# One transpose for attention's 1/l with its exponentials behind the copies, and seven block products in place of eight in the output projection

## The chip, the cores and the metric

One NeuronCore of a Trainium2 chip runs the whole program. The metric is device microseconds from start to end of one execution; less is better. TensorE (PE in the profile, its weight loads PEld) multiplies, VectorE (DVE) and ScalarE (ACT) work elementwise, GpSimd (POOL) issues gathers, and SyncE (SP) issues most of the other transfers.

## What is computed

One layer of a hybrid decoder. Four token mixers work side by side on slices of one input projection, their gated outputs are set next to each other as `mixed`, and one output projection adds them to the input. All numbers are float32. The prompt has 2048 tokens, the decoded samples are 8 sequences of 4 tokens with 8192 tokens of paged history each.

```python
h = rmsnorm(x, norm_g)
z = h @ w_in                                  # 1024 -> all mixers' columns
s = q @ k.T * scale + c_q - c_k               # mixer A: attention, 4 heads x 64, causal
o_a = softmax(s) @ v                          # here: (exp(s - max) @ v) * 1/l
mixed = concat(o_a * silu(g_a), o_b * silu(g_b), o_c * silu(g_c), o_d * silu(g_d))
y = rmsnorm(x + mixed @ w_out, final_norm_g)  # w_out: 1024 x 1024
```

## The kernel before, in words

Each engine has its own program, written out by hand; semaphores order them, and on each engine the order in the code is the order on the chip. Stages follow one another: input projection, attention over the prompt, the RWKV mixer, sums for its norm, and the output projection with the second half of the samples' attention.

**Attention.** There are 32 items j, one for each block of 128 queries and each pair of heads (`ITEMS`). Item j has `blocks(j)` = j // 8 + 1 key blocks of up to 512 keys. TensorE makes scores (`scores`, line 1002), VectorE adds the decays and takes the row maximum (`row_max`, 1980 and 1986), ScalarE takes the exponentials (`soft`, 1573, shown under the helper's line 1462) and their row sum l, TensorE transposes the probabilities (`turn`, shown under the helper's line 797), ScalarE copies them out of PSUM (`turned`, 1581), TensorE multiplies with the values (`values`, 1027). For 1/l, `scale_rows` (2002) takes reciprocals and writes, for each of the two heads, the identity times 1/l (2006); when the last block's products are done, TensorE multiplies a block of ones with it (1033), two matmuls that the chip runs as four, and 1/l stands along the free axis of PSUM. `finish` (2008) multiplies. ScalarE's order in an item (1585 to 1592): the copies of blocks 0 and 1, the next item's exponentials of head 0, the copies of block 2, the exponentials of head 1, the copies of block 3.

At the items in `KEYS_AT` (8, 11, 13, 15, 17, 19 and then every one from 21 to 30) TensorE also multiplies one step of the samples' cached keys (`key_step`, 1044). The keys come into one buffer, `k_early`: SyncE waits for the step before, then issues 16 transfers (line 563, `key_pages`), then the item's gate store (534) and the next gate load (527). After item 29's step SyncE issues one more round of key pages and then the RWKV stage's first load (`pair_load`, 576 and 577).

**Output projection.** Sixteen token tiles T of 128 rows, two column halves o of 512. `project` (1381) does 8 matmuls of 128x128 by 128x512 into one PSUM bank; the chip runs each as two instructions, so 16 instructions under line 1387 make one (T, o). After each, `value_tile` (1326) multiplies two of the 64 value tiles of the samples (under 1081): every value tile is 1 MB, gathered by GpSimd into one of 4 slots (697) as soon as the tile four before it is done. `combine` (1340) needs what `keep_values` (2236) has copied on VectorE. VectorE adds a tile to its rows of x (`residual`, 2253), ScalarE squares and sums (`norm`, 1687), VectorE scales (`final`, 2266). SyncE loads `mixed` tiles from memory (`mix_load`, 613) two tiles ahead into two buffers, stores the rows (`y_out`, 637) and then loads the rows of x two tiles on (650). Before its first `residual` VectorE waits for the final norm's gain (`pids_in`, 2251), which SyncE loads (632, 634) once the RWKV mixer's output is ready.

Of the kernel before, what the change touches and what calls it, by code (L numbers as in the profile page):

```python
# [86 lines left out]
def build(nc, I, O):  # L87
    ctx = ExitStack()
    with ctx:
# [179 lines left out]
        ck_rest = area(4096, 4, SEQ - 512)  # L269
        diag = (pw_diag, smp[:, :, :, :].rearrange("p m t x -> p (m t x)")[:, 0:2 * P].rearrange("p (h x) -> p h x", h=2))  # L270
        ck_diag = area(HT + 23890, 2, 2, P)
# [50 lines left out]
        def part(base, off, *shape):  # L322
# [4 lines left out]
            if len(shape) == 2:  # L327
# [69 lines left out]
                  for x in (area(HT + 17448, 4096), area(HT + 21544, 4096), zst[:, :, :].rearrange("p a b -> p (a b)")[:, 0:4096])]  # L397
# [24 lines left out]
        gf_s, same_row = area(7232, 256), area(7488, SMP)  # L422
        mt = (area(14656, 6, P), area(15616, 6, P))
        gate_s = sb("gate_s", [P, 2, SMP])
# [4 lines left out]
        pids = pwo[0:1, :, :].rearrange("p t o -> p (t o)").bitcast(I32)  # L429

        gate_in = [(x_in[n], X_SEEN[n] + (16 if n < 2 else 0)) for n in range(4)] + [(kq_in, 64), (ck_in[0], 16)]
        gate_out = [(mixa_stored[0], 0), (mixa_stored[1], 0), (s_in, 16)]
# [10 lines left out]
        again = dict(new_mm='gm_mm', neg='gm', p='tok', pT_tr='tok_tr', pT='kv', l_bc='tt0', l_mm='kv_mm', li='pcur', pv_mm='mt_mm', pv='q', po_mm='qt_mm',  # L443
                     o='d', y_mm='x_mm', y_sum='st', pT_d='tr', bonus='tt')
        D = {n: R[old] for n, old in again.items()}
# [17 lines left out]

        def done_in(b):
            last = DT * b + DT - 1
            return next(h for h in range(32) if first_of[h + 1] > last) // 2

# [4 lines left out]
        def _(sp):  # L472
# [140 lines left out]
            def mix_load(T, n=P):  # L613
                u, c = T % 2, T * P
                if T < TT:
                    sp.dma_start(mt[u][:, 0:2, 0:n], mixT[MIX_A:MIX_A + 2].rearrange("e p t -> p e t")[:, :, c:c + n]).then_inc(q_in[u], 16)
                sp.dma_start(mt[u][:, 2:6, 0:n], mixT[MIX_C:MIX_D + 2].rearrange("e p t -> p e t")[:, :, c:c + n]).then_inc(q_in[u], 16)

# [20 lines left out]
            yp = O['y_prompt'][0]  # L639
            for T in range(TT):  # L640
                u = T % 2
                sp.wait_ge(D['y_mm'], D0['y_mm'] + T + 1)
                if T + 2 < TT:
                    mix_load(T + 2)
                elif T + 2 == TT:
                    mix_load(TT, SMP)
                sp.wait_ge(h_ready, T + 1)
                y_out(yp[T * P:(T + 1) * P, :], u)
                if T + 2 < TT:
                    sp.dma_start(zst[:, u, 0:D_MODEL], xp[(T + 2) * P:(T + 3) * P, :]).then_inc(kvt_in[u], 16)  # L650
                elif T + 2 == TT:
                    for ct in range(4):
                        sp.dma_start(zst[32 * ct:32 * ct + 32, u, 0:256], xs[:, ct * 256:(ct + 1) * 256]).then_inc(kvt_in[u], 16)
            sp.wait_ge(h_ready, TT + 1)
# [139 lines left out]
        def _(pe):  # L794
# [596 lines left out]
            pe.wait_ge(wo_in, 16 * 8)  # L1391
            for T in range(TT):
                pe.wait_ge(q_in[T % 2], 32 * (T // 2 + 1))
                if T >= 2:
                    pe.wait_ge(D['y_sum'], D0['y_sum'] + T - 1)
                for o in range(2):
                    project(T, o)
                    for n in range(first_of[2 * T + o], first_of[2 * T + o + 1]):
                        value_tile(n)
                    if o == 0:  # L1400
                        for b in range(DEC_BATCH):
                            if done_in(b) + 1 == T:
                                combine(b)
            pe.wait_ge(q_in[0], 32 * (TT // 2) + 16)
            pe.wait_ge(mixas_ready, 2)
            pe.wait_ge(D['y_sum'], D0['y_sum'] + TT - 1)
            for k, e in enumerate((2, 3, 4, 5, 6, 7, 0, 1)):
                l = o_rw[:, e - 2, SEQ:T_ALL] if e in (2, 3) else mt[0][:, e if e < 2 else e - 2, 0:SMP]
                for ct in range(4):
                    last = mm(psum[32 * ct:32 * ct + 32, 0, 0:256], l, wo[e][:, ct * 256:(ct + 1) * 256], k == 0, k == 7)  # L1410
            last.then_inc(D['y_mm'], 1)
# [7 lines left out]
        def _(act):  # L1419
# [267 lines left out]
            def norm(T, w=D_MODEL):  # L1687
                u = T % 2
                act.wait_ge(D['y_sum'], D0['y_sum'] + T + 1)
# [13 lines left out]
        def _(dve):  # L1703
# [567 lines left out]

            def finished(T):
                for b in range(DEC_BATCH - 1):
                    if done_in(b) + 1 == T:
                        outputs_of(b)
                for b in range(DEC_BATCH):
                    if done_in(b) == T:
                        keep_values(b)

            v.reduce_sum(same_row[:, :], ident[:, :].rearrange("p (c s) -> p s c", c=4), AX.X).then_inc(mixas_ready, 1)  # L2280
            finished(-1)
            for T in range(TT):
                if T == TT - 1:
                    outputs_of(DEC_BATCH - 1)
                    dve.wait_ge(D['o'], D0['o'] + 4 * DEC_BATCH)
                    dve.wait_ge(ga_in, 32)
                    dve.wait_ge(D['y_mm'], D0['y_mm'] + TT - 1)
                    v.tensor_tensor(mt[0][:, 0:2, 0:SMP], o_s[:, :, :], gate_s[:, :, :], ALU.mult).then_inc(mixas_ready, 1)
                residual(T)
                final(T)  # L2290
                finished(T)
            dve.wait_ge(D['y_mm'], D0['y_mm'] + TT + 1)
            dve.wait_ge(kvt_in[0], 16 * (TT // 2 + 4))
            v.tensor_tensor(zst[:, 0, 0:256], zst[:, 0, 0:256], psum[:, 0, 0:256], ALU.add).then_inc(D['y_sum'], 1)
            dve.wait_ge(D['po_mm'], D0['po_mm'] + DEC_BATCH + 1)
# [80 lines left out]
```

## Time and profile before

| | us |
|---|---|
| median of 3 runs | 1729.21 (1725.97 to 1730.66) |
| profiled execution, its own time | 1729.4 |
| its span, from the first to the last instruction | 1727.5 |
| TensorE busy in it | 1646.3 (95%) |
| mean granted TensorE clock | 0.99 of full speed |

The span is what the rows are told in: their times count from its start. A row of the chain or of the timeline is: start, length, engine, line, operation, tiles, how many instructions are merged in it, and in brackets the idle time of that engine ahead of it and what ended that. A busy time adds up overlapping instructions once. The granted clock is 1.00 at full speed.

### The profile page before, as it was taken

To read this page: it belongs to the slowest core of one execution; us is meant where nothing else is said; L and a number is where in the kernel's file an instruction comes from. 1 tells how busy PE (TensorE), PEld (TensorE's weight loads), DVE (VectorE), ACT (ScalarE), POOL (GpSimd) and SP (SyncE) were. 2 spreads that over 40 slices of the span, in tenths; PEclk is the share of its full clock that TensorE was granted. 3 is DMA by queue.
4 is the path that set the end of the run, shared out by engine and by line. 5 is a ranking of instruction groups with operands and counts; after the bars stand their busy time and mean duration, and the time that the engine had idled before them with its cause. 6 is when DMAs were issued, how large, how long until landed. Compare 5 with 4: busy or idle time off the path is not lost.

```text
span 1727.5 us, 32756 instructions
## 1 busy us (share of the span) xinstructions
PE 1646.3 (95%) x13662; PEld 987.5 (57%) x13662; DVE 766.7 (44%) x1703; ACT 486.2 (28%) x948; POOL 118.3 (7%) x166
## 2 busy tenths in 40 slices
PE   6999999999999899999989989989899889999998
PEld 3555555555555455568545655677788754444443
DVE  5550399963212145350187655535545473112112
ACT  5301100001033632400155645542333280000001
POOL 1100000011100001000000000000000002212210
PEclk9999999999999999999999999999999989999999
DMA  6223231247531315663175545586657378988983
GB/s 255 97 100 124 98 123 38 74 165 193 160 123 37 137 47 214 234 215 117 25 246 147 151 131 159 152 252 200 205 168 230 120 298 323 312 309 300 315 305 113
DMA packets 150893, 302.88 MB, mean 175 GB/s; under 512 B 16821, under 2 KB 121477, under 8 KB 132374
## 3 DMA queue, kind: packets, MB, share of 16 engines
q1 hardware_dynamic: 128810, 155.65, 28.6%
q0 software_dynamic: 17280, 117.18, 19.9%
q10 hardware_dynamic: 4656, 27.96, 4.1%
q8 instruction: 108, 1.77, 0.4%
q14 instruction: 39, 0.32, 0.1%
HBM read 237.88 MB, written 65.10 MB: 175 GB/s over the span
## 4 chain that ended last, share of the span: by engine, by line
PE 69%; DVE 14%; DMA 6%; ACT 5%; SPq 3%; issue 3%; POOL 0%; ACTq 0%; DVEq 0%
PE psum L826 24%; PE psum L1081 13%; PE psum L1387 13%; DVE big L1803 9%; PE psum L907 4%; PE psum L1044 3%; PE psum L797 3%; SPq L563 3%; PE psum L1002 2%; PE psum L1027 2%; ACT big L1462 2%; PE psum L852 2%; DMA rkv<-big 1%; DMA big<-in_aux 1%; DMA big<-zT 1%
## 5 line engine op out<-in xcount | busy, mean ns | idle before, releaser
L826 PE MATMUL psum<-big,wbuf 128*128 128x416 f32 x1920 | 677.3, 514 | 13.8 <-DVE big L1709 11.0
L826 PEld LDWEIGHTS psum<-big,wbuf 128*128 128x128 f32 x1920 | 365.2, 191 | 320.4 <-issue 315.3
L1081 PE MATMUL psum<-big 64*64 64x64 f32 (+2 forms) x5328 | 209.5, 266 | 13.4 <-issue 7.5
L1435 ACT ACTIVATE zst<-psum 128x416 f32<-128x416 f32 x123 | 63.0, 517 | 532.8 <-PE psum L826 532.8
L1081 PEld LDWEIGHTS psum<-big 64*64 64x64 f32 (+1 forms) x5328 | 158.5, 132 | 73.0 <-issue 48.2
L1387 PE MATMUL psum<-big 128*128 128x512 f32 x384 | 173.2, 600 | 0.0
L1803 DVE SCALAR_TENSOR_TENSOR big<-big,pars 128x2048 f32<-128x2048 f32 x120 | 148.2, 1298 | 1.1
L1387 PEld LDWEIGHTS psum<-big 128*128 128x128 f32 x384 | 70.4, 190 | 86.4 <-issue 86.4
L697 POOL DMA_INDIRECT big<-in_cache_v,pidx x64 | 61.1, 954 | 736.2 <-PE psum L1044 485.9
L2258 DVE TENSOR_TENSOR zst<-zst,psum 128x1024 f32<-128x1024 f32 x16 | 19.5, 1221 | 192.4 <-PE psum L1387 192.4
L797 PE MATMUL psum<-ident,big 128*128 128x128 f32 (+1 forms) x556 | 80.9, 283 | 15.3 <-ACT wbuf L1581 5.0
L1692 ACT ACTIVATE big<-zst 128x1024 f32<-128x1024 f32 (+1 forms) x17 | 17.3, 1019 | 270.8 <-DVE zst L2258 269.1
L797 PEld LDWEIGHTS psum<-ident,big 128*128 128x128 f32 (+1 forms) x556 | 60.1, 145 | 37.2 <-issue 15.3
L1027 PE MATMUL psum<-wbuf,big 128*64 128x128 f32 x544 | 76.8, 281 | 0.2 <-DVE big L2018 0.2
L1027 PE MATMUL psum<-big 128*64 128x128 f32 x544 | 76.8, 281 | 0.0
L1027 PEld LDWEIGHTS psum<-wbuf,big 128*64 128x64 f32 x544 | 57.6, 137 | 28.0 <-issue 23.9
L1002 PE MATMUL psum<-big 64*128 64x512 f32 (+3 forms) x320 | 72.8, 566 | 0.6 <-ACT zst L1435 0.6
L1980 DVE CUSTOM_DVE_ANT_0 big<-psum,big 128x512 f32<-128x512 f32 (+3 forms) x92 | 50.3, 583 | 48.8 <-PE psum L1002 48.5
L1581 ACT COPY wbuf<-psum 128x512 f32<-128x512 f32 (+3 forms) x80 | 41.4, 518 | 104.6 <-PE psum L797 104.2
L1081 PE MATMUL psum<-wbuf 64*64 64x64 f32 (+1 forms) x1280 | 58.7, 226 | 5.2 <-issue 5.1
L907 PE MATMUL psum<-big 128*128 128x260 f32 (+1 forms) x272 | 61.0, 383 | 0.0
L1462 ACT ACTIVATE big<-big 128x416 f32<-128x416 f32 (+4 forms) x78 | 59.3, 817 | 4.2 <-DMA big<-in_xT 2.9
(253 smaller groups left out, 1655.0 us busy)
## 6 DMA issues: line engine op xcount, KB each, us to landing
big<-in_k_pages SPq DMA_DIRECT2D x432, 128.0 KB, 2.3
zT<-zst ACTq DMA_DIRECT2D x25, 1040.0 KB, 6.1
wbuf<-in_w_slots SPq DMA_DIRECT2D x24, 512.0 KB, 4.1
big<-zT POOLq DMA_DIRECT2D x11, 1024.0 KB, 5.6
zst<-in_k_pages SPq DMA_DIRECT2D x80, 128.0 KB, 2.6
rwS<-big POOLq DMA_DIRECT2D x8, 1024.0 KB, 4.2
big<-rwS SPq DMA_DIRECT2D x8, 1024.0 KB, 5.8
zst<-in_x_prompt SPq DMA_DIRECT2D x16, 512.0 KB
```

The lines of the kernel that those rows point to most:

```text
L563: sp.dma_start(to[:, n % DEC_BATCH, n // DEC_BATCH, :, :], I['k_pages'][bass.ds(page, 1)].rearrange("o p r c -> (o p) r c")).then_inc(s, 16)
L697: g.indirect_dma_start(out=dst, out_offset=None, in_=cache, in_offset=bass.IndirectOffsetOnAxis(ap=idx, axis=0)).then_inc(s, 16)
L797: return nc.tensor.transpose(out, in_, ident[0:k, 0:k])
L826: last = nc.tensor.matmul(psum[:, m % CHUNKS, 0:CW], w[:, k, :], x, start=(k == 0), stop=(k == KT - 1))
L907: last = nc.tensor.matmul(psum[0:r, n % CHUNKS, 0:VF], hT[:, k, n * P:n * P + r], wvf[:, k, :], start=(k == 0), stop=(k == KT - 1))
L1002: last = nc.tensor.matmul(psum[:, 2 * (b % 2) + h, 0:w], kq[hs, 1, pr, i * P:(i + 1) * P], kq[hs, 0, pr, c * 512:c * 512 + w], start=True, ...
L1027: last = nc.tensor.matmul(psum[h * 64:h * 64 + 64, 6 + j % 2, 0:P], vtok[:, k, (2 * pr + h) * 64:(2 * pr + h + 1) * 64], probsT[h][:, k * ...
L1081: return nc.tensor.matmul(out, l, r, start=start, stop=stop, skip_group_check=True)
L1387: last = nc.tensor.matmul(psum[0:n, 2 * u + o, :], l, wo[e][:, o * 512:(o + 1) * 512], start=(k == 0), stop=(k == 7))
L1435: nc.scalar.activation(zst[:, u, c * CW:(c + 1) * CW], psum[:, m % CHUNKS, 0:CW], f, scale=0.125 if n in (QA, QA + 1) else 1.0).then_inc(z ...
L1462: nc.scalar.activation(out, in_, f, **kw).then_inc(s, 1)
L1803: last = v.scalar_tensor_tensor(out, in_, w, out, ALU.mult, ALU.add)
```

## The change

Attention: VectorE writes 1/l of the two heads as one tile of 128 x 2 x 64 (a broadcast copy) in place of two scaled identities, and TensorE transposes that tile in place of the multiplication with ones. ScalarE's order changes where an item has four blocks (items 24 to 31): the next item's two exponentials come behind the copies of blocks 2 and 3, where they came behind those of blocks 1 and 2.

Output projection: tiles 0 and 1 stay as they are. Tiles 2p and 2p + 1 (p from 1 to 7) are done together as a 2 x 2 by 2 x 2 block product, with half of `mixed`'s columns as the inner block, in seven products of 4 matmuls where there were eight. VectorE makes the sums: 16 operations on 128x512 once for the weights (`weight_sums`), 8 on 128x256 for each pair (`row_sums`), and 7 additions of 128x512 for each pair (`product_added`) where there were 2 of 128x1024. Products 0, 2, 4 and 6 run up in one bank, which VectorE reads in between; 3 and 5 in another. `mixed` tiles get a third buffer.

```diff
 # PE, values(j, c), last block
-                    pe.wait_ge(scaled, 2 * j + 2)
-                    for h in range(2):
-                        last = nc.tensor.matmul(psum[h * 64:h * 64 + 64, 6 + j % 2, P:2 * P], ones_a[:, 0:64], diag[j % 2][:, h, :], start=True, stop=True,
-                                                tile_position=(0, h * 64), skip_group_check=True)
-                    last.then_inc(o_mm, 1)
+                    pe.wait_ge(scaled, j + 1)
+                    transpose(psum[:, 6 + j % 2, P:2 * P], spread[j % 2]).then_inc(o_mm, 1)
 # DVE, scale_rows(j)
-                for h in range(2):
-                    v.tensor_scalar(diag[j % 2][:, h, :], ident[:, :], linv[:, j % 2, h:h + 1], None, ALU.mult).then_inc(scaled, 1)
+                v.tensor_copy(spread[j % 2].rearrange("p (h x) -> p h x", h=2), linv[:, j % 2, :].unsqueeze(2).to_broadcast([P, 2, CH])).then_inc(scaled, 1)
 # ACT
-                    if more and c == min(1, blocks(j) - 1):
+                    if more and c == (0, 1, 1, 2)[blocks(j) - 1]:
                         soft(j + 1, 0)
-                    if more and c == min(2, blocks(j) - 1):
+                    if more and c == blocks(j) - 1:
                         soft(j + 1, 1)
 # PE, output projection
+            def product(p, q):
+                T = 2 * p
+                free = (1 if p == 1 else 2 if p == 2 else y_count(p - 2, 6), 1 if p == 1 else y_count(p - 1, 1), y_count(p, 0),
+                        2 if p == 1 else y_count(p - 1, 5), y_count(p, 2), y_count(p, 3), y_count(p, 4))[q]
+                pe.wait_ge(D['y_sum'], D0['y_sum'] + free)
...
+                for k in range(4):
...
+                    last = mm(psum[:, y_bank(p, q), :], l, r, k == 0 and q in (0, 1, 3), k == 3)
+                last.then_inc(D['y_mm'], 1)
-            for T in range(TT):
+            for T in range(2):
+                mixed(T)
                 for o in range(2):
                     project(T, o)
+                    value_tiles(2 * T + o)
+                    if T == 1 and o == 0:
+                        combine(0)
+            for p in range(1, TT // 2):
+                mixed(2 * p)
+                product(p, 0)
+                product(p, 1)
+                value_tiles(4 * p)
+                if p == 1:
+                    pe.wait_ge(D['t_sum'], D0['t_sum'] + 16)
+                product(p, 2)
+                value_tiles(4 * p + 1)
+                product(p, 3)
+                product(p, 4)
+                value_tiles(4 * p + 2)
+                combine(p)
+                product(p, 5)
+                value_tiles(4 * p + 3)
+                mixed(2 * p + 1)
+                product(p, 6)
 # DVE, behind the wait for pids_in
+            weight_sums()
+            residual(0)
+            final(0)
+            keep_values(0)
+            row_sums(1, 0)
+            row_sums(1, 1)
+            residual(1)
+            final(1)
+            outputs_of(0)
+            for p in range(1, TT // 2):
+                product_added(p, 0)
+                product_added(p, 1)
+                product_added(p, 2)
+                keep_values(p)
+                product_added(p, 3)
+                if p + 1 < TT // 2:
+                    row_sums(p + 1, 0)
+                product_added(p, 4)
+                outputs_of(p)
+                if p + 1 < TT // 2:
+                    row_sums(p + 1, 1)
...
+                product_added(p, 5)
+                final(2 * p)
+                product_added(p, 6)
+                final(2 * p + 1)
 # SP
             mix_load(1)
+            mix_load(2)
...
+            def rows_done(T):
+                sp.wait_ge(h_ready, T + 1)
+                y_out(yp[T * P:(T + 1) * P, :], T % 2)
                 if T + 2 < TT:
+                    sp.dma_start(zst[:, T % 2, 0:D_MODEL], xp[(T + 2) * P:(T + 3) * P, :]).then_inc(kvt_in[T % 2], 16)
...
+            for p in range(1, TT // 2):
+                rows_done(2 * p - 2)
+                sp.wait_ge(D['y_mm'], D0['y_mm'] + (2 if p == 1 else y_count(p - 1, 6)))
...
+                    mix_load(2 * p + 2)
...
+                rows_done(2 * p - 1)
+                if 2 * p + 3 < TT:
+                    sp.wait_ge(D['y_mm'], D0['y_mm'] + y_count(p, 1))
+                    sp.wait_ge(D['s_sum'], D0['s_sum'] + 6 * p)
+                    mix_load(2 * p + 3)
```

`y_count(p, q)` is the running number of product q of pair p; `product_added(p, 0)` and `(p, 3)` also wait for the rows of x of tiles 2p and 2p + 1.

## Rows read from the trace of the kernel before

**Rows 1.** The page, part 4: the chain that ended last, by engine.

```profile
PE 69%; DVE 14%; DMA 6%; ACT 5%; SPq 3%; issue 3%; POOL 0%; ACTq 0%; DVEq 0%
```

**Rows 2.** Chain in order of time, output projection: start us, us, what.

```profile
1453.20 2.41 PE psum L1081 x36
...
1546.78 7.06 PE psum L1387 x16
1553.84 2.41 PE psum L1081 x34
...
1572.69 1.86 PE psum L1081 x32
```

**Rows 3.** Windows of the output projection: five engines' busy us (instructions), granted clock, DMA share, GB/s.

```profile
1441.00:1460.00 19.00, 19.00 (x104) 8.52 (x103) 3.43 (x6) 2.63 (x4) 3.76 (x4) 1.00 0.94 339
...
1441.00:1697.00 256.00, 256.00 (x1385) 112.72 (x1384) 46.02 (x92) 20.21 (x43) 50.73 (x54) 1.00 0.89 307
```

**Rows 4.** Window of attention's first items, the same columns.

```profile
870.00:895.00 25.00, 19.63 (x162) 11.98 (x164) 23.47 (x119) 13.71 (x37) 1.84 (x2) 0.93 0.85 296
```

**Rows 5.** Attention, item 15, TensorE; then VectorE's scaled identities of the item behind it.

```profile
951.06 0.39 PE L1033 MATMUL psum<-smp,big 128*64 128x128 f32 x4
951.38 1.09 PE L797 MATMUL psum<-ident,big 128*128 128x128 f32 x8
...
954.53 0.49 DVE L2006 TENSOR_SCALAR pw_diag<-ident,linv 128x128 f32<-128x128 f32 x2
```

**Rows 6.** Key steps of items 23, 27, 29 (PE), the key pages issued before each (SPq).

```profile
1029.12 2.78 PE L1044 MATMUL psum<-big,lora 128*32 128x256 f32 x32 [3.25 <-DMA big<-in_k_pages]
1087.32 1.93 PE L1044 MATMUL psum<-big,lora 128*32 128x256 f32 x32
1116.74 1.93 PE L1044 MATMUL psum<-big,lora 128*32 128x256 f32 x32
...
1017.51 9.22 SPq L563 DMA_DIRECT2D big<-in_k_pages  x16
...
1076.14 8.10 SPq L563 DMA_DIRECT2D big<-in_k_pages  x16
...
1104.89 9.10 SPq L563 DMA_DIRECT2D big<-in_k_pages  x16
```

**Rows 7.** TensorE's wait for ScalarE's copies in item 28.

```profile
1099.74 1.04 PE L797 MATMUL psum<-ident,big 128*128 128x128 f32 x6 [0.94 <-ACT wbuf L1581]
```

**Rows 8.** End of attention: SyncE's last key pages; chain, the RWKV stage's first load.

```profile
1129.85 8.45 SPq L563 DMA_DIRECT2D big<-in_k_pages  x16
...
1138.83 7.03 DMA big<-rkv
```

**Rows 9.** Timeline of VectorE around the beginning of the output projection.

```profile
1404.29 5.10 DVE L2211 TENSOR_TENSOR big<-zst,big 128x416 f32<-128x416 f32 x10
...
1445.41 0.37 DVE L2280 TENSOR_REDUCE big<-ident 128x32 f32<-128x128 f32 x1 [12.98 <-DMA big<-in_final_norm_g]
1445.70 1.21 DVE L2258 TENSOR_TENSOR zst<-zst,psum 128x1024 f32<-128x1024 f32 x1
...
1450.90 0.42 DVE L2240 COPY big<-psum 128x256 f32<-128x256 f32 x1
```

**Rows 10.** Window behind item 23's wait of 3.25 us, the columns of rows 3.

```profile
1030.00:1034.00 4.00, 4.00 (x26) 1.62 (x20) 0.06 (x1) 0.00 (x0) 0.00 (x0) 0.57 0.00 0
```

**Rows 11.** Timeline of VectorE: the addition of one later tile.

```profile
1553.88 1.22 DVE L2258 TENSOR_TENSOR zst<-zst,psum 128x1024 f32<-128x1024 f32 x1 [12.87 <-PE psum L1387]
```

**Rows 12.** SyncE's timeline: the gain's load; then, behind that tile, a load of x rows.

```profile
1431.59 0.33 SPq L632 DMA_DIRECT2D big<-in_final_norm_g  x1
...
1558.64 0.65 SPq L650 DMA_DIRECT2D zst<-in_x_prompt  x1
```

**Rows 13.** SyncE's DMA queue, packets, MB, share: from 1558 to 1568, from 1568 to 1573.

```profile
q1 hardware_dynamic: 287, 1.05, 25.6%
...
q1 hardware_dynamic: 1, 0.00, 0.0%
```

More of the change, by code:

```diff
@@ L422, in build @@
         gf_s, same_row = area(7232, 256), area(7488, SMP)
-        mt = (area(14656, 6, P), area(15616, 6, P))
+        mt = (area(14656, 6, P), area(15616, 6, P), pars[:, 99:867].rearrange("p (e x) -> p e x", e=6))
+        EA, EB = (0, 1, 4, 5), (6, 7, 2, 3)
+        t_sum = [area(HT + 8196 + 4804 * (n // 2) + n % 2 * 2048, 4, 512) for n in range(4)]
+        s_low = [[zst[:, n // 2, 1056 + n % 2 * 512:1312 + n % 2 * 512] for n in range(4)],
+                 [lora[:, 0, :], pwo[:, 0, :], area(7520, 256), pw_diag[:, :, :].rearrange("p t x -> p (t x)")]]
+        s_high = [[zst[:, n // 2, 1312 + n % 2 * 512:1568 + n % 2 * 512] for n in range(4)],
+                  [lora[:, 1, :], pwo[:, 1, :], area(7776, 256), smp[:, :, :, :].rearrange("p m t x -> p (m t x)")[:, 0:2 * P]]]
         gate_s = sb("gate_s", [P, 2, SMP])
@@ L462, in build, with y_count, y_rows, y_bank @@
         first_of = [4 + min(60, 2 * h) for h in range(33)]
-        def done_in(b):
-            last = DT * b + DT - 1
-            return next(h for h in range(32) if first_of[h + 1] > last) // 2
+        def y_count(p, q):
+            return 2 + 7 * (p - 1) + q + 1
+        def y_rows(T):
+            return T + 1 if T < 2 else y_count(T // 2, 5 + T % 2)
+        def y_bank(p, q):
+            return (1, 2, 0 if p % 2 else 3)[0 if q == 1 else 1 if q in (3, 5) else 2]
         block = ctx.enter_context(nc.Block())
@@ L1391, in _, with mixed, value_tiles, left @@
             pe.wait_ge(wo_in, 16 * 8)
[L1392 to L1395, printed above, removed]
+            def mixed(T):
+                s, seen = mixed_in[T % 3]
+                pe.wait_ge(s, seen + 32 * (T // 3 + 1))
+            def value_tiles(h):
+                for n in range(first_of[h], first_of[h + 1]):
+                    value_tile(n)
+            def left(T, k, high):
+                if high and k >= 2:
+                    return o_rw[:, k - 2, T * P:(T + 1) * P]
+                return mt[T % 3][:, 4 * high + k, :]
@@ L1409, in _ @@
                 for ct in range(4):
-                    last = mm(psum[32 * ct:32 * ct + 32, 0, 0:256], l, wo[e][:, ct * 256:(ct + 1) * 256], k == 0, k == 7)
+                    last = mm(psum[32 * ct:32 * ct + 32, 3, 0:256], l, wo[e][:, ct * 256:(ct + 1) * 256], k == 0, k == 7)
             last.then_inc(D['y_mm'], 1)
@@ L1688, in norm @@
                 u = T % 2
[L1689 removed]
+                act.wait_ge(D['y_sum'], D0['y_sum'] + (y_rows(T) if T < TT else y_count(TT // 2, 0)))
                 if T >= 2:
@@ L2270, in final, with weight_sums @@
                 scaled_row(T, D_MODEL, gf[:, :])
[L2272 to L2278, printed above, removed]
-            v.reduce_sum(same_row[:, :], ident[:, :].rearrange("p (c s) -> p s c", c=4), AX.X).then_inc(mixas_ready, 1)
[L2281 to L2284, printed above, removed]
+            def weight_sums():
+                dve.wait_ge(wo_in, 16 * 8)
+                dve.wait_ge(mixb_ready, 2 * CHUNKS)
+                for k in range(4):
+                    v.tensor_tensor(t_sum[0][:, k, :], wo[EA[k]][:, 512:1024], wo[EA[k]][:, 0:512], ALU.subtract).then_inc(D['t_sum'], 1)
+                for k in range(4):
+                    v.tensor_tensor(t_sum[2][:, k, :], wo[EB[k]][:, 512:1024], wo[EA[k]][:, 512:1024], ALU.subtract).then_inc(D['t_sum'], 1)
+                for k in range(4):
+                    dve.wait_ge(D['t_sum'], D0['t_sum'] + k + 1)
+                    v.tensor_tensor(t_sum[1][:, k, :], wo[EB[k]][:, 512:1024], t_sum[0][:, k, :], ALU.subtract).then_inc(D['t_sum'], 1)
+                for k in range(4):
+                    dve.wait_ge(D['t_sum'], D0['t_sum'] + 8 + k + 1)
+                    v.tensor_tensor(t_sum[3][:, k, :], wo[EB[k]][:, 0:512], t_sum[1][:, k, :], ALU.subtract).then_inc(D['t_sum'], 1)
@@ new lines, in flat, with row_sums, halves_of, value_rows @@
+            def flat(a):
+                return a.rearrange("p e x -> p (e x)")
+            def row_sums(p, part):
+                T = 2 * p
+                a, b, low, high = mt[T % 3], mt[(T + 1) % 3], s_low[p % 2], s_high[p % 2]
+                done = D0['s_sum'] + 6 * (p - 1)
+                def halves_of(x):
+                    return x.rearrange("p (t x) -> p t x", t=2)
+                def value_rows(t):
+                    return o_rw[:, :, t * P:(t + 1) * P]
+                if part == 0:
+                    for t in (T, T + 1):
+                        dve.wait_ge(mixed_in[t % 3][0], mixed_in[t % 3][1] + 32 * (t // 3 + 1))
+                    v.tensor_tensor(low[0], flat(b[:, 0:2, :]), flat(b[:, 4:6, :]), ALU.add).then_inc(D['s_sum'], 1)
+                    v.tensor_tensor(halves_of(high[0]), b[:, 2:4, :], value_rows(T + 1), ALU.add).then_inc(D['s_sum'], 1)
+                    dve.wait_ge(D['s_sum'], done + 2)
+                    v.tensor_tensor(low[1], low[0], flat(a[:, 0:2, :]), ALU.subtract).then_inc(dve_chain, 1)
+                    ch.n += 1
+                    v.tensor_tensor(high[1], high[0], flat(a[:, 2:4, :]), ALU.subtract).then_inc(D['s_sum'], 1)
+                    return
+                v.tensor_tensor(low[2], flat(a[:, 0:2, :]), flat(b[:, 0:2, :]), ALU.subtract).then_inc(dve_chain, 1)
+                ch.n += 1
+                v.tensor_tensor(high[2], flat(a[:, 2:4, :]), flat(b[:, 2:4, :]), ALU.subtract).then_inc(D['s_sum'], 1)
+                dve.wait_ge(D['s_sum'], done + 3)
+                ch.join()
+                v.tensor_tensor(low[3], flat(a[:, 4:6, :]), low[1], ALU.subtract).then_inc(D['s_sum'], 1)
+                v.tensor_tensor(halves_of(high[3]), value_rows(T), halves_of(high[1]), ALU.subtract).then_inc(D['s_sum'], 1)
@@ new lines, in product_added @@
+            def product_added(p, q):
+                T = 2 * p
+                if q in (0, 3):
+                    t = T + q // 3
+                    dve.wait_ge(kvt_in[t % 2], 16 * (t // 2 + 1))
+                dve.wait_ge(D['y_mm'], D0['y_mm'] + y_count(p, q))
+                if q in (1, 4, 5):
+                    dve.wait_ge(D['y_sum'], D0['y_sum'] + y_count(p, (0, 3, 2)[(1, 4, 5).index(q)]))
+                u, o = ((0, 0), (0, 0), (0, 1), (1, 1), (1, 1), (0, 1), (1, 0))[q]
+                row = zst[:, u, o * 512:(o + 1) * 512]
+                v.tensor_tensor(row, row, psum[:, y_bank(p, q), :], ALU.add).then_inc(D['y_sum'], 1)
@@ L2285, in _ @@
                     dve.wait_ge(D['o'], D0['o'] + 4 * DEC_BATCH)
                     dve.wait_ge(ga_in, 32)
[L2287 to L2292, printed above, removed]
+                    v.tensor_tensor(mt[TT % 3][:, 0:2, 0:SMP], o_s[:, :, :], gate_s[:, :, :], ALU.mult).then_inc(mixas_ready, 1)
@@ L2293, in _ @@
+                product_added(p, 5)
+                final(2 * p)
+                product_added(p, 6)
+                final(2 * p + 1)
+            dve.wait_ge(D['y_mm'], D0['y_mm'] + y_count(TT // 2, 0))
             dve.wait_ge(kvt_in[0], 16 * (TT // 2 + 4))
-            v.tensor_tensor(zst[:, 0, 0:256], zst[:, 0, 0:256], psum[:, 0, 0:256], ALU.add).then_inc(D['y_sum'], 1)
+            v.tensor_tensor(zst[:, 0, 0:256], zst[:, 0, 0:256], psum[:, 3, 0:256], ALU.add).then_inc(D['y_sum'], 1)
             dve.wait_ge(D['po_mm'], D0['po_mm'] + DEC_BATCH + 1)
```

50 lines of the change are left out of this document (26 added, 24 removed).

## The prediction

> **What bounds it now.** First I read the chain that ended last, by engine: TensorE holds 69% of it [rows 1]. Then I followed it in order of time through the two stages that change. In the output projection the chain is TensorE alone, groups of 16 products and value tiles without a gap [rows 2], and the windows confirm it: TensorE is busy 256 of 256 us at granted clock 1.00 [rows 3]. But the same row has the DMA engines at 0.89 with 307 GB/s. A pair of tiles takes 4 x 7.06 + 2 x 2.41 + 2 x 1.86 = 36.7 us [rows 2], so it moves 11.3 MB. Attention is not of one kind: in its first items VectorE is busy 23.5 of 25 us [rows 4], in the middle TensorE runs through, and from item 21 on, where every item has a key step, some steps wait for key pages [rows 6].
>
> **Attention, part by part.** *TensorE.* Four instructions go: the next work begins 0.32 us after them, at 951.38 [rows 5]. One transpose comes; eight take 1.09 us there, so about 0.12. Gain 0.20 us in an item that TensorE bounds. *VectorE.* Two scaled identities take 0.49 [rows 5], one broadcast copy of the same size should take half: gain 0.24 in an item that VectorE bounds. The copy itself stands in no row; from nothing to the full 0.49 it moves an item by 0.25 either way, and I take half because it writes as many elements as one of the two.
>
> *Who collects it.* A key step's pages are issued after the step before, so the loop is step, start of issue, 16 issues, landing. Before item 23 the issues end at 1017.51 + 9.22 = 1026.73 and the step begins at 1029.12, waiting: 2.4 us to land. By that measure item 27's step (issues end at 1084.24) has 1087.32 - 1084.24 - 2.4 = 0.7 us of slack and item 29's (1113.99) 0.4; item 28's, read the same way, lies a little above them [rows 6]. I take 2.0 for the three; items 22 to 26 have none. So items 0 to 7 give 8 x 0.24 = 1.9, items 8 to 11 and 14 to 21 give 12 x 0.20 = 2.4, items 12 and 13 nothing that I count, for their key loop of two items is about as long. Sum 4.3, and 2.0 from the slack: **6.3 us**.
>
> *The exponentials' move* touches items 24 to 31 alone. There TensorE waits 0.94 us for copies queued behind an exponential [rows 7], and that wait should go; but up to item 29 the key pages are late next, so beyond the 2.0 already counted I cost it at nothing. The later exponential has some 4 us before the next item's transposes want it (a key step of 1.9 and scores lie between). Past item 29 the RWKV stage begins when its first load lands, 7.03 us after an issue queued behind 8.45 us of key pages on SyncE [rows 8], which hang from item 29's step: the gain passes on whole, and what TensorE saves in items 30 and 31 is lost.
>
> **Output projection, part by part.** *Products.* One of eight half groups goes: 7.06 / 2 = 3.5 us in each of 7 pairs, **-24.5**. The additions of PSUM rows move from 2 x 1.22 to 7 of about 0.65 and the row sums add 8 of about 0.35; VectorE was busy 46 of 256 us [rows 3], and with some 5 us more in a pair of 33 it stays hidden behind products. If that cover went, product 2 would wait for product 0's addition.
>
> *The weight sums* are not hidden. They stand behind the same wait for the gain and ahead of tile 0's `residual`, which now begins at 1445.70 [rows 9]. Ten operations of 416 elements take 5.10 us, so one of 512 about 0.61 and sixteen 9.8. `residual`, `final` and then `keep_values` follow: 5.2 us from 1445.70 to 1450.90, and 0.42. So `keep_values` ends at 1461.1. TensorE stands at the first `combine` when its two value tiles are done, at 1453.20 + 1.86 = 1455.1 [rows 2]; before, the copy was there 4 us early. Now it waits **+6.1 us**, with tile 1's second half and every later product queued behind. For the sums' price the row has ten operations back to back at 510 ns each. The Trainium skill (VectorE: DVE Perf Modes, section on the TRN2 errata) has a float32 addition at (N + 151) / 0.96 ns: by it, as an estimate, sixteen of 512 take 11.1 us, the wait is 1.3 us longer and the sum ends at 1711.9. The trace disagrees at 416 elements, where the rule makes 591, and it decides.
>
> *The clock.* After a wait of 3.25 us [rows 6] the next four microseconds had a granted clock of 0.57 [rows 10], about 1.2 GHz for most of them: 4 x 0.43 = 1.7 us lost. The wait at `combine` is longer, so I add **+1.7**.
>
> *Transfers.* The bytes of a pair stay at 11.3 MB while the pair shrinks to 33.2 us: 339 GB/s. The stage has had that once, over 19 us, at a share of 0.94 [rows 3]; scaled from the whole stage it would be 0.98. The tightest landing is that of the rows of x of an even tile. SyncE issued such a load 4.8 us after its tile's addition began [rows 11, 12], so it comes 0.65 + 4.8 - 1.22 = 4.2 us after product 5. Product 2 of the next pair begins 0.2 + 1.9 + 10.3 + 0.2 + 1.9 = 14.5 us after product 5 and wants the addition (0.75) before: 9.5 us to land. Issued at 1558.64, the old one had landed by 1568 with the store ahead of it [rows 12, 13]: 9.3 us. At 10% more filling I take 10.2, so a wait of 0.7 us in each of 6 pairs: **+4.2**. Its bounds are none and, by the gain's load, issued at 1431.59 and landed at 1445.4 [rows 9, 12], 13.8 us: 4.3 us a pair, 26 in all. I stay near the old load of x because it is the same transfer. The mixed tiles are loaded earlier than they are read by more than that; `mix_load(2)` adds 0.4 MB before the stage, behind which SyncE only waits.
>
> The tail stays: the samples' products follow the last product as they followed the last tile.
>
> **The sum.** -6.3 - 24.5 + 6.1 + 1.7 + 4.2 = -18.8. The profiled execution took 1729.4 us (span 1727.5), 0.2 over the median of the runs, so **1710.6**.
>
> **Rivals.** (a) *Transfers keep up*: 339 GB/s at 0.94 speaks for it, no wait for x rows: 1706.4. (b) *Transfers hold the pair*: the landing needs 11.5 us, as the gathers ahead of it, now less evenly spaced, fill the queues; 2 us a pair, 7.8 more: 1718. (c) *The clock falls in attention*: TensorE now stands longer at each key step of items 22 to 30; every wait that ends at half speed lengthens its step from 1.93 to 2.78 [rows 6], which is in the key loop: 9 x 0.85 = 7.7, 1718. For it: the item with 3.25 us of waiting did fall. Against: I expect some 1.5 us in most. (d) *Attention gives nothing*, if the key loop already sets more items than I counted: 1717. (e) *Slower*: x rows land as the gain did, 13.8 us. Then product 2 waits 4.3 us in six pairs, longer than the wait behind which the clock fell, at 1.7 more each: 36 in place of 4.2, 1742. It decides from a landing of some 12.8 us, where the wait passes 3.25 and the clock's price joins: 6 x 4.95 = 30, over the 23 us that the rest gains. Against it: no load of x in the trace shows it.
>
> **Chances.** Forecast 0.46, (a) 0.18, (b) 0.17, (c) 0.09, (d) 0.04, (e) 0.06. The range reaches from beyond (a), if the slack in attention is larger, to beyond (b) and (c): 1702 to 1722; (e) and combinations of (b) with (c) are left out. A difference of 0.3%, 5.2 us, is about what a measurement of this kernel can tell from none. Faster by more: all but (e) and the combinations, 0.86; within: 0.08; slower: 0.06.
>
> **What would show it.** Right: pairs of about 34 us, DMA share near 0.97; a TensorE wait of some 6 us at the first `combine` with VectorE's sixteen sums ahead of it; no waits for ScalarE in items 24 to 29 but longer ones for key pages; the RWKV stage beginning some 6 us sooner. Wrong: no wait at `combine`; pairs at 36 us or more, or TensorE waiting on value tiles; VectorE late with a partial sum; attention shorter by 10 us, or not at all.

## The result, and the profile after

The changed kernel takes 1715.7 us in the median of 12 runs (1709.2 to 1724.7), the kernel before 1728.0 beside it (1722.9 to 1730.7): a ratio of 0.9938, 95% interval 0.9921 to 0.9954, some 11 to 12 us less. The forecast was 1710.6. The profiled execution took 1712.3 us, its span is 1710.4: 17.1 less than the span before, more than the runs as a whole show. So the first question is where these 17.1 us lie. Cut at instructions that both kernels have, in us:

| Stage | before | after | difference |
|---|---|---|---|
| start to attention's first scores | 864.4 | 862.6 | -1.8 |
| scores to the key step of item 8 | 34.4 | 34.1 | -0.2 |
| item 8 to item 21 | 102.3 | 101.3 | -1.0 |
| item 21 to item 29 | 115.7 | 116.0 | +0.3 |
| item 29 to the RWKV stage's first product | 29.2 | 29.1 | 0 |
| RWKV stage, to tile 1's first product | 300.2 | 297.3 | -2.9 |
| tile 1 | 18.3 | 27.2 | +8.9 |
| 14 tiles, now 7 pairs | 253.0 | 230.9 | -22.1 |
| the samples' products to the end | 10.1 | 11.9 | +1.8 |

The first and the sixth line are code that the change leaves alone; they differ from one execution to the next (from RWKV's first product to VectorE's last reciprocal ahead of the gain the twelve traces of this study have 283 to 291 us). Without these two lines 12.4 us are left, which is what the medians show. Attention gave 1 us of them; the output projection gave 22.1 and took 10.6 back.

The chain by engine, beside [rows 1]: TensorE has lost two points, SyncE has won two.

```profile
PE 67%; DVE 14%; DMA 6%; SPq 5%; ACT 4%; issue 3%; ACTq 0%; DVEq 0%
```

**Attention.** TensorE's waits there (engine, line, waited for: us in total, times, longest), of the kernel before and then of the changed one:

```profile
PE psum L797 <- ACT wbuf L1581: 8.2, 14, 1.1
PE psum L1044 <- DMA big<-in_k_pages: 6.5, 5, 3.2
```

```profile
PE psum L1069 <- DMA big<-in_k_pages: 13.4, 10, 3.1
PE psum L825 <- ACT wbuf L1649: 2.4, 8, 0.3
```

The waits for ScalarE's copies fell by 5.8 us, those for key pages rose by 6.9. The chain of the changed kernel (start us, us, what) shows why the one became the other:

```profile
1067.14 3.50 DMA big<-in_k_pages
1070.68 2.83 PE psum L1069 x32
...
1085.67 1.98 PE psum L1069 x32
1087.67 0.97 SPq L573
1088.80 0.34 SPq L578
...
1097.60 2.13 DMA big<-in_k_pages
1099.77 1.98 PE psum L1069 x32
```

Key step, SyncE's wait for it (L573), sixteen issues (L578), landing, next key step: in this stretch the chain never leaves the loop. One turn is 1099.77 - 1085.67 = 14.1 us. The kernel before took as long from item 21's step to item 29's, 115.7 us, though there TensorE waited for pages at the steps of items 22 to 26 alone. Key steps of item 26 before, then of items 26 and 29 after, beside [rows 6]:

```profile
1073.01 1.93 PE L1044 MATMUL psum<-big,lora 128*32 128x256 f32 x32 [0.26 <-DMA big<-in_k_pages]
```

```profile
1070.68 2.81 PE L1069 MATMUL psum<-big,lora 128*32 128x256 f32 x32 [3.05 <-DMA big<-in_k_pages]
...
1114.07 1.93 PE L1069 MATMUL psum<-big,lora 128*32 128x256 f32 x32 [0.66 <-DMA big<-in_k_pages]
```

So the stretch has two parts. From the end of item 26's step to the start of item 29's it took 1116.74 - 1074.94 = 41.8 us and takes 1114.07 - 1073.49 = 40.6: 1.2 less. From item 21's step to the end of item 26's it took 73.9 and takes 75.4: 1.5 more. Of that 1.1 are long key steps: 3.0 and 2.8 us in items 23 and 26, at a granted clock of 0.62 and 0.66, where the kernel before had one of 2.78.

**The new transpose**, TensorE's timeline of item 15, beside [rows 5]:

```profile
948.62 0.27 PE L1055 MATMUL psum<-big 128*64 128x128 f32 x1
948.83 0.33 PE L825 MATMUL psum<-ident,pw_diag 128*128 128x128 f32 x1
948.99 1.04 PE L825 MATMUL psum<-ident,big 128*128 128x128 f32 x8
```

Value products follow each other at 0.11 us; the transpose behind one begins 0.21 after it, and the next transposes 0.16 later. Before, the same stretch took 0.42 us (value product at 950.96, transposes at 951.38); now 0.37. At 949.96 the scores follow, 1.34 us after the value product; before it was 1.44 (952.40 less 950.96). The gain is 0.10 an item.

**The first combine.** TensorE's timeline, then VectorE's, beside [rows 9]; in brackets the wait and what ended it:

```profile
1447.57 1.93 PE L1106 MATMUL psum<-big 128*32 128x256 f32 x32
1455.97 1.04 PE L1106 MATMUL psum<-big 128*128 128x16 f32 x4 [6.47 <-DVE big L2307]
1456.85 7.31 PE L1412 MATMUL psum<-big 128*128 128x512 f32 x12
```

```profile
1440.38 0.37 DVE L2397 TENSOR_REDUCE big<-ident 128x32 f32<-128x128 f32 x1 [11.15 <-DMA big<-in_final_norm_g]
1440.67 2.48 DVE L2343 TENSOR_TENSOR big<-big 128x512 f32<-128x512 f32 x4
...
1450.29 1.22 DVE L2325 TENSOR_TENSOR zst<-zst,psum 128x1024 f32<-128x1024 f32 x1
...
1455.50 0.42 DVE L2307 COPY big<-psum 128x256 f32<-128x256 f32 x1
```

VectorE stands 11.15 us for the gain, then makes sums for 9.6, and TensorE waits 6.47 for the copy behind them. Windows of the projection, with the columns of [rows 3]:

```profile
1456.00:1460.00 4.00, 4.00 (x8) 2.34 (x9) 2.69 (x8) 0.00 (x0) 0.00 (x0) 0.50 0.99 394
...
1582.00:1616.00 34.00, 33.85 (x206) 14.92 (x202) 12.17 (x27) 2.71 (x6) 7.51 (x8) 1.00 0.91 341
```

Behind the wait the granted clock is 0.50, 1.2 GHz. The second window, of one pair's length, has 341 GB/s at a DMA share of 0.91. What TensorE and its weight loads wait for in this stage:

```profile
PE psum L1106 <- DVE big L2307: 6.5, 1, 6.5
```

```profile
PEld psum L1106 <- DVE zst L2395: 2.2, 4, 0.7
```

The weight loads' waits for VectorE's additions (L2395) are 2.2 us in four. One more has no releaser in the view. A load of x, VectorE's addition of pair 2's product 0 that needs it, and the product 2 that needs the addition:

```profile
1499.98 1.41 SPq L663 DMA_DIRECT2D zst<-in_x_prompt  x1
```

```profile
1510.52 1.48 DVE L2395 TENSOR_TENSOR zst<-zst,psum 128x512 f32<-128x512 f32 x2 [5.46 <-issue]
```

```profile
1511.26 3.70 PE L1106 MATMUL psum<-big,zst 128*128 128x512 f32 x8 [1.33 <-issue]
```

Product 0 was done at 1504.65, so it was the load that came last, 10.5 us after its issue. In the other five pairs the addition begins 8.8 to 9.4 us after the load is issued; the mean of the six is 9.35. Behind them TensorE pauses once more, 0.2 us. One of them on the chain:

```profile
1601.18 9.34 DMA zst<-in_x_prompt
```

**The end.** The kernel before, `final(14)` on VectorE; then SyncE, VectorE and TensorE of the changed kernel behind the samples' products:

```profile
1703.75 1.28 DVE L2264 SCALAR_TENSOR_TENSOR big<-zst,rstd,big 128x1024 f32<-128x1024 f32 x1 [0.27 <-ACT rstd L1695]
```

```profile
1699.44 2.16 SPq L666 DMA_DIRECT2D zst<-in_x_sample  x4
```

```profile
1704.69 0.42 DVE L2429 TENSOR_TENSOR zst<-zst,psum 128x256 f32<-128x256 f32 x1 [1.94 <-DMA zst<-in_x_sample]
```

```profile
1705.71 0.24 PE L1106 MATMUL psum<-ss,big 128*32 128x1 f32 x8 [3.50 <-ACT big L1760]
```

The samples' rows of x go into tile 14's rows of `zst`, so their load waits for `final(14)`. That used to come a whole tile ahead of the samples' products (it ended at 1705.0, the products began at 1717.4). A pair's two tiles now finish 3.7 us apart, the load is issued when the samples' products are already running, and VectorE stands for it.

### The profile page after: what moved, and what is told of

Read it like the earlier page. It is cut to its first block, busy times and chain, and to the rows that moved or that the text cites. A ratio compares the mean times of both kernels' runs of the same rounds, so it can differ in the third digit from the quotient of the medians.

```text
span 1710.4 us, 32596 instructions
## 1 busy us (share of the span) xinstructions
PE 1623.9 (95%) x13510; PEld 977.1 (57%) x13510; DVE 805.5 (47%) x1778; ACT 486.5 (28%) x948; POOL 121.1 (7%) x166
## 3 DMA queue, kind: packets, MB, share of 16 engines
q1 hardware_dynamic: 128810, 155.65, 29.1%
## 4 chain that ended last, share of the span: by engine, by line
PE 67%; DVE 14%; DMA 6%; SPq 5%; ACT 4%; issue 3%; ACTq 0%; DVEq 0%
PE psum L854 29%; PE psum L1106 21%; DVE big L1871 9%; SPq L578 4%; PE psum L1069 4%; PE psum L935 4%; PE psum L825 3%; PE psum L1030 2%; PE psum L1055 2%; PE psum L880 2%; DMA big<-in_k_pages 1%; ACT big L1530 1%; DMA zst<-in_x_prompt 1%; DMA big<-in_aux 1%; PE psum L1314 1%
## 5 line engine op out<-in xcount | busy, mean ns | idle before, releaser
L1106 PE MATMUL psum<-big 64*64 64x64 f32 (+3 forms) x5456 | 266.0, 273 | 19.8 <-DVE big L2307 6.5
L1106 PEld LDWEIGHTS psum<-big 64*64 64x64 f32 (+2 forms) x5456 | 183.4, 134 | 108.5 <-issue 75.1
L2395 DVE TENSOR_TENSOR zst<-zst,psum 128x512 f32<-128x512 f32 x49 | 33.7, 688 | 106.3 <-PE psum L1106 80.0
L1069 PE MATMUL psum<-big,lora 128*32 128x256 f32 x864 | 54.2, 392 | 13.4 <-DMA big<-in_k_pages 13.4
L1055 PEld LDWEIGHTS psum<-big 128*64 128x64 f32 x544 | 58.4, 139 | 0.0
```

The source lines that it names most:

```text
L1069: last = nc.tensor.matmul(psum[32 * ct:32 * ct + 32, bank, 0:256].rearrange("p (i c) -> p i c", i=2), qbd[:, pr, b * 32:(b + 1) * 32], pag ...
L1106: return nc.tensor.matmul(out, l, r, start=start, stop=stop, skip_group_check=True)
```

## The experiments

Two theories came out of this. **Key loop:** attention's gain went into the key pages; it is worth a microsecond or two as things stand, and more only if the pages come sooner. **As forecast:** attention gives 6.3 us and the projection the rest. The experiments take the two parts apart, then undo each of the three losses.

### The attention part alone

The kernel before with the transpose, the spread copy and the new place of the exponentials.

> The kernel before with the attention part of the change alone (one transpose of the spread 1/l, the exponentials behind the copies); the output projection stays as it was. Theory, from the trace of the changed kernel: from item 21 on the loop of the key pages sets every item, in both kernels (item 21's key step to item 29's: 115.7 us before, 115.9 after), so nothing is gained there; a switch from value products to a transpose costs 0.10 us, so an item that TensorE bounds gains 0.10, not 0.20; items 0 to 7 gain at most 1.9. Sum 1 to 3 us, a ratio of 0.9983 to 0.9994, and item 21 to item 29 again in 115 to 116 us. Rival, the forecast as it stood: 6.3 us, a ratio of 0.9964, with item 21 to item 29 some 2 us shorter.

Measured: ratio 0.9992 (0.9974 to 1.001). The forecast's 0.9964 lies outside. Key steps of items 21 and 29, then the waits for pages:

```profile
998.52 1.93 PE L1041 MATMUL psum<-big,lora 128*32 128x256 f32 x32
...
1113.04 1.93 PE L1041 MATMUL psum<-big,lora 128*32 128x256 f32 x32 [1.07 <-DMA big<-in_k_pages]
```

```profile
PE psum L1041 <- DMA big<-in_k_pages: 12.7, 10, 3.2
```

114.5 us for these items, item 8 to 21 in 101.5. The attention part, alone, cannot be told from no change.

### The projection part alone

The changed kernel with the attention part taken back.

> The changed kernel with its attention part undone (the four products with scaled identities and the old place of the exponentials); the output projection is the changed one. Theory: products -24.5, waits for sums of partial rows and x rows +2.4, the wait at the first combine and the half clock behind it +8.9, a later end behind the last product +1.7 (the samples' rows of x are loaded only when tile 14 is finished): -11.5 us, a ratio of 0.9933. Rival: attention gave its 6.3 us and the projection only the rest of what was measured, 10.7 - 6.3 = 4.4 us, a ratio of 0.9975.

Measured: 0.9929 (0.9906 to 0.9952), beside 0.9933 expected; the rival's 0.9975 lies outside. TensorE waits 5.1 us at the first combine here. The whole of the result comes from the projection.

### The sums of weights ahead of the gain

```
+            weight_sums()
             dve.wait_ge(pids_in, 96)
...
-            weight_sums()
             residual(0)
```

> The changed kernel with the sixteen sums of weights ahead of VectorE's wait for the gain in place of behind it. Theory: VectorE stands 11.2 us at that wait, the sums take 9.7 and fit there; the first combine then finds its value copied, TensorE's wait of 6.5 us goes, and with it the half clock behind it (1.9 us in the tile after): 8.4 us less than the changed kernel, a ratio to the kernel before of about 0.989. Rival: something else is late at the same place (the first row sums, the loads of x or of the mixed tiles, which then have 8 us less before the pairs begin), and TensorE waits for it: under 3 us gained, a ratio of 0.992 or more.

Measured: 0.9887 (0.9866 to 0.9909). VectorE's timeline:

```profile
1429.37 2.50 DVE L2342 TENSOR_TENSOR big<-big 128x512 f32<-128x512 f32 x4
...
1440.76 0.38 DVE L2398 TENSOR_REDUCE big<-ident 128x32 f32<-128x128 f32 x1 [1.63 <-issue]
...
1446.26 0.42 DVE L2307 COPY big<-psum 128x256 f32<-128x256 f32 x1
```

and TensorE's, where the combine's four products stand in one group with the value products, without a wait:

```profile
1447.64 2.48 PE L1106 MATMUL psum<-big 128*32 128x256 f32 x36
```

The sums fit into the time in which VectorE stood for the gain. From that line's start to pair 1's first product is 11.2 us, 20.1 in the changed kernel (1447.57 to 1467.67): 8.9 us, of which 6.5 are the wait and the rest the half clock behind it. The theory holds; nothing else was late there.

### The samples' rows of x two tiles earlier

```
-                        sp.dma_start(zst[32 * ct:32 * ct + 32, 0, 0:256], ...).then_inc(kvt_in[0], 16)
+                        sp.dma_start(zst[32 * ct:32 * ct + 32, 0, 1056:1312], ...).then_inc(pids_in, 16)
```

The new line stands behind the last load of mixed tiles.

> The changed kernel with the samples' rows of x loaded into a free area two tiles earlier, in place of into tile 14's rows behind their last reader. Theory: in the profile of the changed kernel VectorE stands 1.9 us for these rows behind the samples' products, and the stretch from the end of these products to the end of the kernel takes 8.2 us, 6.5 before the change: 1.7 us come back, TensorE's wait ahead of its last eight products falls from 3.5 to 1.7. A ratio to the changed kernel of 0.999. Rival: the square of tile 15 on ScalarE or the store of tile 15 is as late, and nothing comes back.

Measured: 0.9910 (0.9892 to 0.9928). The wait ahead of the last eight products:

```profile
1707.61 0.24 PE L1105 MATMUL psum<-ss,big 128*32 128x1 f32 x8 [1.47 <-ACT big L1759]
```

It is 1.5 us, 3.5 in the changed kernel, and the end of the samples' products (1706.1) is 6.2 us ahead of the end of the span (1712.3), 8.2 in the changed kernel and 6.4 in the kernel before. The trace shows the 2 us; the ratio, whose interval touches that of the changed kernel, cannot resolve them.

### The exponentials back in their old place

```
-                    if more and c == (0, 1, 1, 2)[blocks(j) - 1]:
+                    if more and c == min(1, blocks(j) - 1):
...
-                    if more and c == blocks(j) - 1:
+                    if more and c == min(2, blocks(j) - 1):
```

> The changed kernel with the exponentials back in their old place among the copies; the transpose stays. Theory: in items 22 to 30 the key pages are late next, so what TensorE saves at ScalarE's copies it waits at the key step; with the old place the waits for ScalarE come back (8.2 us in 14 in the kernel before, 2.4 in 8 now) and the waits for key pages fall by about as much (13.4 to 7 or 8 us), item 21 to item 29 stays at 115 to 117 us, and the time is that of the changed kernel, a ratio to the kernel before of 0.992 to 0.994. Rival: the move itself is worth 2 us or more, and item 21 to item 29 takes 118.

Measured: 0.9906 (0.9872 to 0.9940), item 21 to 29 in 117.4 us. The median lies below the expected range; the interval holds all of it.

```profile
PE psum L825 <- ACT wbuf L1649: 8.5, 15, 1.1
PE psum L1069 <- DMA big<-in_k_pages: 7.6, 5, 3.3
```

The two waits change places as the theory said, 6 us each, and no difference in time from the changed kernel is shown. The 117.4 by itself decides nothing: kernels with the new place and late pages have 114.5 to 117.4 there.

### Half of the key pages issued by GpSimd

```
                 for n, page in enumerate(pages):
+                    if 7 <= k < KEARLY and n >= 8:
+                        break
...
+            for k in range(7, KEARLY):
+                pool.wait_ge(sc_mm, k)
...
+                for n, page in enumerate(pages, 8):
+                    pool.dma_start(k_early[...], I['k_pages'][...]).then_inc(out_stored, 16)
```

> The changed kernel with half of the 16 key pages of each step of items 22 to 30 issued by GpSimd, which has nothing to do there, and half by SyncE. Theory: 16 issues take SyncE 8.1 to 10.2 us of each loop, 8 take 4 to 5, so the pages land some 4 us earlier and TensorE's 13.4 us of waiting for them go to 3 at most: items 21 to 29 in 105 to 107 us in place of 116, a ratio to the kernel before of 0.987 to 0.989. Rival: eight issues by GpSimd take as long as sixteen by SyncE (its gathers take 0.94 us each), or its pages land later: no gain, 0.993 or more.

> The kernel before with half of the key pages of items 22 to 30 issued by GpSimd. Theory: its 6.5 us of waits for key pages go, but its waits for ScalarE's copies (8.2 us in 14) stay: item 21 to item 29 in 109 to 112 us, a ratio of 0.996 to 0.997. Against the run before in the same items this tells what the attention part of the change is worth once the pages are early: 4 to 6 us in these items, of which it gives none while they are late. Rival: both kernels come to the same length there, since VectorE or ScalarE bounds the items anyway; then the exponentials' move is worth nothing in either case.

Measured: 0.9813 (0.9781 to 0.9846) for the changed kernel, 0.9950 (0.9931 to 0.9969) for the kernel before. Item 21 to 29 takes 103.4 and 109.8 us. Waits of the changed kernel with two queues, then its chain (the pages land some 5 us after SyncE's last issue), then the waits of the kernel before with two queues:

```profile
PE psum L1079 <- DMA big<-in_k_pages: 4.1, 5, 1.6
...
PE psum L835 <- ACT wbuf L1661: 2.1, 7, 0.3
```

```profile
1060.81 4.92 DMA big<-in_k_pages
```

```profile
PE psum L807 <- ACT wbuf L1593: 8.2, 14, 1.1
...
PE psum L1054 <- DMA big<-in_k_pages: 2.4, 2, 1.5
```

The changed kernel comes out below the 105 to 107 us and the 0.987 expected, the kernel before inside its 109 to 112. So the key loop was the bound of these items in the changed kernel. In the kernel before it bounded only the first part of them. Its key steps of items 26 and 29 with two queues:

```profile
1070.14 1.93 PE L1054 MATMUL psum<-big,lora 128*32 128x256 f32 x32
...
1113.87 1.93 PE L1054 MATMUL psum<-big,lora 128*32 128x256 f32 x32
```

They are 43.7 us apart, as with late pages (1116.74 - 1073.01): all that early pages gave this kernel lies ahead of item 26's step. With the key loop out of the way the attention part is worth 109.8 - 103.4 = 6.4 us in them; the kernel before gains less from early pages, since there TensorE waits for ScalarE's copies, 8.2 us with one queue and with two.

### Early pages, old exponentials

Which half of the attention part is that? The kernel of the last experiment with the exponentials' old place.

> The changed kernel with the key pages from two queues, and the exponentials back in their old place. Theory: with early pages the exponentials' place decides, and the transpose gives 0.10 us an item: items 21 to 29 took 103.4 us with both parts and 109.8 with neither, so 109 here, with 6 to 8 us of TensorE's waits for ScalarE's copies back; 5 to 6 us slower than the kernel with both, a ratio to the kernel before of 0.984 to 0.986. Rival: the transpose made the difference, and items 21 to 29 stay at 103 to 105 us.

Measured: 0.9857 (0.9836 to 0.9878), item 21 to 29 in 110.3 us.

```profile
PE psum L835 <- ACT wbuf L1661: 8.5, 15, 1.1
PE psum L1079 <- DMA big<-in_k_pages: 4.1, 3, 2.0
```

The exponentials' place makes all of the 6 to 7 us, the transpose nothing that shows in these items. The transpose's own gain shows where TensorE is not stopped, from item 8 to 21: 102.3 to 102.6 us in the three traces with scaled identities, 101.0 to 101.5 in the nine with the transpose, so 12 items at 0.09.

### The versions together

> The changed kernel with the sums of weights ahead of the wait for the gain and the samples' rows of x loaded early. Theory: the two gains add, 8.4 and 1.7 us, since one lies at the first combine and the other behind the last product: a ratio to the kernel before of 0.987 to 0.988; TensorE waits neither at the first combine nor more than 1.8 us ahead of the last eight products. Rival: with the pairs starting 8 us sooner, the loads of x and of the mixed tiles are late by as much in the first pairs, and the ratio stays at 0.991.

Measured: 0.9866 (0.9832 to 0.9901). No wait at the first combine; 1.5 us ahead of the last eight products, and 1.5 in two for VectorE's additions. The theory's 0.987 to 0.988 lies inside, the rival's 0.991 outside.

> The changed kernel with the sums of weights first, the samples' rows early and the key pages from two queues: the version that the experiments point to. Theory: the three gains lie in different stages and add, some 7 to 8, 1.7 and 12 us on top of the changed kernel's 11: a ratio to the kernel before of 0.973 to 0.977. Rival: the projection's gain is partly given back by the loads of x, 0.980.

Measured: 0.9775 (0.9756 to 0.9795), 1690.7 us in the median, beside 1729.5 of the kernel before: the fastest of all. It lies between the theory and its rival. The trace shows the rival's part: the seven pairs take 232.4 us, 230.9 in the changed kernel, and TensorE pauses for VectorE's additions 3.1 us in four, 1.6 in two there. The weight loads' waits, beside 2.2 above:

```profile
PEld psum L1117 <- DVE zst L2405: 4.5, 4, 1.9
```

## Why the prediction came out as it did

The sign, the range and the main term were right; the size was too large, -18.8 us where the runs give some 11 to 12. Step by step:

- **Products, -24.5:** right. A pair takes 230.9 / 7 = 33.0 us, 36.1 before: 3.1 less, where 3.5 were forecast; 0.4 went back.
- **x rows, +4.2:** right in place, too large in size. The 22.1 us of gain in the pairs against 24.5 of products leave 2.4. Of these 1.6 are TensorE's pauses at product 2, where the forecast has them, but in two pairs and not in six; where the rest went no row tells. The step that failed is "at 10% more filling I take 10.2": the loads landed in 8.8 to 10.5 us, 9.35 in the mean, beside 9.3 before, and two of them passed the slack, by 1.3 and 0.2. The slack was forecast at 9.5, with three products at 10.3 us that are 10.6 by the prediction's own 3.5; 10.5 less the pause of 1.33 makes it 9.2. The bytes per second were forecast at 339 and measured at 327 to 341 in windows of 34 us from 1480 to 1650, at a share of 0.90 to 0.92, not 0.97. Rival (a) was nearly right here.
- **Wait at the first combine, +6.1:** right in place, cause and size, 6.47. The sums took 9.6 us, 0.60 each, as worked out from the row of 416 elements. The Trainium skill (VectorE: DVE Perf Modes, section on the TRN2 errata) would have made them 11.1; the trace does not agree. In five other traces of the same order the wait was 2.1 to 5.1, with the time at which TensorE and the gain arrive, so that 6.47 comes so near to 6.1 is luck in part.
- **The clock, +1.7:** right in kind, 2.3: from the combine's start to pair 1 took 11.7 us, and 9.4 with the sums first (11.24 less 1.86 for the value tile).
- **"The tail stays":** wrong, +1.8. The samples' products do follow the last product as forecast, but I did not follow the load that tile 14's last reader releases; the experiment with early rows brought the 2 us back.
- **Attention, -6.3:** too large in all three terms, about 1 in the trace. Items 0 to 7, 1.9: the stretch is 33.0 to 35.9 us long in nine traces with the transpose, 34.4 to 35.6 in three without, 1.3 less in the mean, though the two ranges overlap; not far off. Twelve items at 0.20 = 2.4: 12 x 0.09 = 1.1, because the 0.32 us taken for the four products hold 0.10 that a change from value products to transposes costs with or without them (0.21 from one to the other, 0.11 between value products). Slack of items 27 to 29, 2.0: half of it. From the end of item 26's step to item 29's the five traces with the new order and SyncE's pages alone have 40.6 to 41.1 us, the three with the old order 41.8 to 42.1: 1.0 less in the mean. The landing taken was not at fault: counted as the prediction counts, from the end of the issues to the step, it was 1.8 to 3.1 us in the changed kernel's eight loops, 2.5 in the mean beside 2.4. What the sum put at nothing is the clock: "I expect some 1.5 us in most" stands against waits of 3.0, 3.1 and 3.1 us in items 22, 23 and 26, and two of these steps ran long, in the loop that bounds. From item 21's step to the end of item 26's the eight traces spread from 73.6 to 76.4 us with the number and length of such steps, in either order, and that hides the microsecond.
- **The exponentials' move, nothing beyond that:** right, and for the reason given: the key pages are late next. Of the signs, the waits for ScalarE's copies went and those for pages grew; the RWKV stage began 0.9 us sooner after attention's start, not 6. Rival (d) was nearest in attention, for a reason that it names.
- **Rival (c), the clock at key steps:** in part. Two of the nine steps from item 22 to 30 ran long, 3.0 and 2.8 us, each behind a wait of some 3 us, where the trace before had one. The wait alone does not decide it: item 22's step ran 1.93 behind 3.0 us here, and with the projection part alone item 25's ran 3.48 behind 0.81.

## What to carry to other kernels

When a wait is removed from a loop, write out the whole turn of the loop that is late next, with the spread of its parts over all its turns and the price of the clock behind the new waits: here a slack of 2.0 us gave 1.0, and long key steps took it back. Work that is added behind a wait costs its full length, and the same work ahead of the wait costs nothing if its inputs are there: look first at what an engine does while it stands. When tiles are finished in a new order, follow each buffer's last reader to the load that it releases, at the end of the stage too.

## What the runs showed that was not expected

- GpSimd issues eight key pages in 4.6 to 5.0 us beside eight by SyncE in 4.0 to 5.0, but on the chain the last page then lands 4.9 to 5.2 us after the start of SyncE's last issue, where sixteen from SyncE alone landed after 2.1 to 3.5. The packets of the two queues tell which is late: in seven of the eight rounds up to item 29 GpSimd's last page ended 0.3 to 1.5 us behind SyncE's. The split still wins, since half of the issuing is worth 4 us.
- The granted clock in attention's first items had no price where VectorE bounds them. Twelve microseconds of these items with the attention part alone, then with the sums first; from the first scores to the key step of item 8 both take 33.0 us:

```profile
864.00:876.00 12.00, 9.95 (x51) 5.16 (x51) 9.80 (x60) 6.95 (x24) 0.00 (x0) 0.68 0.92 343
```

```profile
866.00:878.00 12.00, 7.61 (x53) 3.80 (x50) 10.08 (x64) 7.21 (x24) 0.00 (x0) 0.97 0.86 350
```
